# A decoder layer on eight cores: first feed-forward block of two token groups run as one slot of twelve tiles

### What is the reference?

```python
x = x + 0.5 * (silu(h @ wg) * (h @ wu)) @ wd      # h = rmsnorm(x); first feed-forward, 1024 -> 2816 -> 1024
z = rmsnorm(x) @ w_in                             # -> q | k | v | u | gv  (1792 columns)
ya = sink_attend(rope(q), rope(k), v)             # sliding window of 128, learned sinks
yg = gelu(u) * (tril(w_s) @ rmsnorm(gelu(gv)) + b)   # chunks of 128
x = x + concat(rmsnorm(ya), rmsnorm(yg)) @ w_out
x = x + 0.5 * (silu(h @ wg2) * (h @ wu2)) @ wd2   # h = rmsnorm(x); second feed-forward
y = rmsnorm(x)                                    # also returned: last k, v and gv rows, updated caches
```

### What does the change do?

The first block of groups 0 and 1 becomes one slot of twelve tiles and four segments of 384 rows; the first block of group 2 follows at once, before any mixing. In the double slot the normalised rows and hidden values of tiles 6 to 11 lie in `wreg`, the buffer of w_in and w_out, which are loaded at its end. The rows of group 1, and those of group 2 after their first block, are written to memory (`aside`) and fetched back before their mixing. All 22 blocks of the first feed-forward are kept in bf16 and read back once. Filler matmuls (`keep_busy`) run between the first transposes; at the start VectorE finishes one tile before the next, and ScalarE scales tiles 3 to 5. The cache of the samples is prepared in the double slot.

```diff
-SLOTS = ((0, 0), (0, 1), (1, 0), (0, 2), (1, 1), (1, 2))
-MIX_SLOT = (1, 2, 4)
+SLOTS = ((0, 0), (0, 2), (1, 0), (1, 1), (1, 2))
+MIX_SLOT = (1, 2, 3)
-STAGED = 3
-KEEP_FROM = (1, 4)
-KEPT = range(5, 16)
+STAGED = 1
+KEEP_FROM = (0, 2)
+KEPT = (range(0, NFC), range(5, 16))
-MIX_DELAY = (6, 0, 0)
+MIX_DELAY = (6, 2, 0)
 def slot_segs(s):
+    if s == 0:
+        return ((0, 384), (384, 384), (768, 384), (1152, 384))
...
             if s == 0 and h == 0:
-                order[1], order[2] = order[2], order[1]
+                order[0:12] = [(c, si) for si in range(2) for c in range(3)] + [(0, 2), (1, 2), (0, 3), (1, 3), (2, 2), (2, 3)]
-CACHE_AT = [FIRST[STAGED] + 6 + 10 * k for k in range(CACHE_PARTS)]
+CACHE_AT = [30 + 10 * k for k in range(CACHE_PARTS)]
...
+    hT2 = wreg[:, 0:6144].rearrange("p (k q) -> p k q", k=KC)
+    hid2 = wreg[:, 14080:22528].rearrange("p (c q) -> p c q", c=HC)
...
+        def keep_busy(n):
+            for _ in range(n):
+                e.matmul(bank(7), lhsT=identb, rhs=masks[:, 1:5, :], start=True, stop=True)
...
         e.wait_ge(S["d_c0"], 32)
+        keep_busy(20)
         for j in range(3):
             norm_transpose(0, j)
+            keep_busy((18, 3, 6)[j])
         for u in range(NU):
+            if u == 1:
+                norm_transpose(0, 3)
             if u == 2:
-                for j in range(3, GT):
-                    norm_transpose(0, j)
+                norm_transpose(0, 4)
+                norm_transpose(0, 5)
...
         load_gu(0)
         prep_rsqrt(0, 0)
+        prep_rsqrt(0, 1)
         load_gu(1)
-        prep_rsqrt(0, 1)
         prep_rsqrt(0, 2)
-        for j in range(3, GT):
-            prep_rsqrt(0, j)
+        prep_rsqrt(0, 3)
         load_gu(2)
+        prep_rsqrt(0, 4)
+        prep_rsqrt(0, 5)
...
-            if 44 <= u < 68 and (u - 44) % 3 == 0:
-                load_w_in((u - 44) // 3)
-            if 68 <= u < 92 and (u - 68) % 3 == 0:
-                load_w_out((u - 68) // 3)
+            if D1[0] <= u < D1[0] + 21 and (u - D1[0]) % 3 == 0:
+                load_w_in((u - D1[0]) // 3)
+            if u == FIRST[1]:
+                load_w_in(KC - 1)
+            if FIRST[1] < u <= FIRST[1] + 16 and (u - FIRST[1]) % 2 == 0:
+                load_w_out((u - FIRST[1] - 2) // 2)
...
+        def put_aside(s, j):
+            gt, i = (j, j) if s == 0 else (tile_no(s, j), GT + j)
+            e.wait_ge(S["v_dres"], DN_NO[s, 1, j, 1] + 1)
+            e.dma_start(out=aside_d[gt - GT, :, :], in_=xres[:, i, :]).then_inc(S[f"d_aside{i - GT}"], 16)
+        def take_back(gt):
...
+            e.dma_start(out=xres[:, i, :], in_=aside_d[gt - GT, :, :]).then_inc(d_x[i], 16)
...
-        for gt in range(GT):
+        for gt in range(2 * GT):
             load_x(gt)
```

More of the change, by code:

```diff
@@ L56, in tile_no, with row_no @@
     return GT * SLOTS[s][1] + j
+def row_no(s, j):
+    return GT + j if s == STAGED else tile_no(s, j) % NX
 def make_units():
@@ L66, in make_units @@
         for h in range(2):
-            order = [(c, si) for c in range(h * HC, (h + 1) * HC) for si in range(2)]
+            order = [(c, si) for c in range(h * HC, (h + 1) * HC) for si in range(len(slot_segs(s)))]
             if s == 0 and h == 0:
-                order[1], order[2] = order[2], order[1]
+                order[0:12] = [(c, si) for si in range(2) for c in range(3)] + [(0, 2), (1, 2), (0, 3), (1, 3), (2, 2), (2, 3)]
             for c, si in order:
@@ L83 @@
 NU = len(UNITS)
+assert D1[0] == 112 and FIRST[1] == 136
 UNIT_GU = [sum(x[0] == "gu" for x in UNITS[:u]) for u in range(NU)]
-CACHE_AT = [FIRST[STAGED] + 6 + 10 * k for k in range(CACHE_PARTS)]
+CACHE_AT = [30 + 10 * k for k in range(CACHE_PARTS)]
 TAIL = 4
@@ L108, in make_preps @@
             no[s, j] = len(no)
-            if s == STAGED:
+            if s == 0 and j >= GT:
+                at[s, j] = (4, 4, 5, 6, 6, 7)[j - GT]
+            elif s == STAGED:
+                at[s, j] = D1[s - 1] + 2 + 3 * i
+            elif s == 3:
                 at[s, j] = D1[s - 1] + (0, 2, 4, 6, 8, 9)[i]
@@ L130, in make_wd_parts @@
 def make_wd_parts():
-    at = {u: (0, 0, k // 4, k % 4) for k, u in enumerate((5, 8, 11, 14, 16, 18, 19, 21))}
+    at = {u: (0, 0, k // 4, k % 4) for k, u in enumerate((14, 17, 20, 23, 28, 32, 36, 40))}
     phases = [(s, h) for s in range(len(SLOTS)) for h in range(2)]
@@ L135, in make_wd_parts @@
         nd = 2 * len(slot_tiles(s))
-        start = FIRST[s] + 2 * HC if h == 0 else D1[s]
+        start = FIRST[s] + len(slot_segs(s)) * HC if h == 0 else D1[s]
         for k in range(4):
@@ L168, in make_ring @@
         x = UNITS[u]
+        if u == 1:
+            take_prep(0, 3)
         if u == 2:
-            for j in range(3, GT):
-                take_prep(0, j)
+            take_prep(0, 4)
+            take_prep(0, 5)
         if x[0] == "gu":
@@ L256, in build_program @@
     dmask_d = din("dmask", [64, 64], BF16)
-    keep_d = nc.dram_tensor("keep", [2, HC, P, 2048], BF16, kind="Internal").ap()
+    keep_d = nc.dram_tensor("keep", [2, NFC, P, 2048], BF16, kind="Internal").ap()
+    aside_d = nc.dram_tensor("aside", [2 * GT, P, DM], F32, kind="Internal").ap()
     scr_d = nc.dram_tensor("scr", [P, 6176], BF16, kind="Internal").ap()
@@ L344, in kept_count @@
         q = NFC * s + c
-        return sum((NFC * t + k) % 3 == q % 3 and NFC * t + k <= q for t in KEEP_FROM for k in KEPT)
+        return sum((NFC * t + k) % 3 == q % 3 and NFC * t + k <= q for i, t in enumerate(KEEP_FROM) for k in KEPT[i])
     def bank(i):
@@ L353, in x_row, with hT_cols, hid_cols @@
     def x_row(s, j):
-        if s == STAGED and j > 0:
-            return staging[(j - 1) % 3]
-        return xres[:, tile_no(s, j) % NX, :]
+        if s == STAGED:
+            return staging[j % 3]
+        return xres[:, row_no(s, j), :]
+    def hT_cols(a, b):
+        return hT2[:, :, a - TOK:b - TOK] if a >= TOK else hT[:, :, a:b]
+    def hid_cols(c, a, b):
+        return hid2[:, c, a - TOK:b - TOK] if a >= TOK else hid[:, c, a:b]
     def pe_program(e):
@@ L387, in gate_up @@
                     i = e.matmul(ps[:, b, 0:w], lhsT=gus[q % 3][:, half + kc * 128: half + (kc + 1) * 128],
-                                 rhs=hT[:, kc, st:st + w], start=(kc == 0), stop=(kc == KC - 1))
+                                 rhs=hT_cols(st, st + w)[:, kc, :], start=(kc == 0), stop=(kc == KC - 1))
                 i.then_inc(S["pe_" + kind], 1)
@@ L392, in down @@
             d = DN_NO[s, h, j, m]
-            segs = slot_segs(s)
-            si = 1 if (j + 1) * P > segs[1][0] else 0
+            si, last_si = (sum((k + 1) * P > g[0] for g in slot_segs(s)) - 1 for k in (j, j - 1))
             first = j == slot_tiles(s)[0]
-            newseg = first or (si == 1 and j * P <= segs[1][0])
+            newseg = first or si != last_si
             cols = 64 if tile_no(s, j) == LAST else P
@@ L405, in down @@
                     e.wait_ge(S["v_hid"], gu_no(s, h * HC + HC - 1, si) + 1)
-                i = e.matmul(ps[0:cols, b, :], lhsT=hid[:, c, j * P:j * P + cols], rhs=wds[m][:, c, :],
+                i = e.matmul(ps[0:cols, b, :], lhsT=hid_cols(c, j * P, j * P + cols), rhs=wds[m][:, c, :],
                              start=(c == 0), stop=(c == HC - 1))
@@ L616, in setup @@
         def setup(u):
-            if u == 4:
+            if u == SETUP_C + 1:
                 e.wait_ge(S["v_setup"], 1)
@@ L667, in prep_sum @@
             f, g = SLOTS[s]
[L668 to L671, removed]
+            if s == STAGED:
+                e.wait_ge(S[f"d_st{j % 3}"], 16 * (j // 3 + 1))
             elif f == 0:
@@ L678, in prep_sum, with prep_scale @@
             square_sum(("prep", s, j), x_row(s, j), DM, 16 + n % 8)
+        def prep_scale(s, j):
+            n = PREP_NO[s, j]
+            e.wait_ge(S["p_rp"], n + 1)
+            e.wait_ge(S["pe_nt"], n - 1)
+            e.activation(out=xsp[n % 2][:, :], in_=x_row(s, j), func=AF.Identity,
+                         scale=stat[:, 16 + n % 8:17 + n % 8]).then_inc(S["v_xsp"], 1)
         def fin_sum(s, j):
@@ L696, in mix_sum @@
         def mix_sum(gt):
-            s = MIX_SLOT[gt // GT] - 1
-            e.wait_ge(S["v_dres"], DN_NO[s, 1, gt % GT, 1] + 1)
+            if gt < GT:
+                e.wait_ge(S["v_dres"], DN_NO[0, 1, gt, 1] + 1)
+            else:
+                e.wait_ge(d_x[gt % NX], 48 if gt < NX else 32)
             if gt >= 2:
@@ L879, in act_program @@
             prep_sum(0, j)
+            if j == 4:
+                prep_scale(0, 3)
+        prep_scale(0, 4)
         for u in range(NU + TAIL):
+            if u == 1:
+                prep_scale(0, 5)
             if u < NU and UNITS[u][0] == "gu":
@@ L932, in fin_scale @@
             n = FIN_NO[s, j]
[L933 removed]
+            row = xres[:, row_no(s, j), :]
             if n == 0:
@@ L959, in residual @@
             rows = 64 if gt == LAST else P
-            xr = xres[0:rows, gt % NX, m * 512:(m + 1) * 512]
```

(111 more changed lines are left out.)

59 lines of the change are left out of this document (29 added, 30 removed).

### What did one profiled run look like?

The page is one execution under the profiler, slowest core; times in us unless marked ns, Lnnn a source line. Parts: engine busy times, 40 slices in busy tenths (PEclk is TensorE's granted clock), DMA queues, the critical chain, the costliest instruction groups (busy, mean ns, idle before and its releaser), DMA issues.

```text
span 1296.3 us, 24252 instructions; the slowest of 8 cores (1283.5 to 1296.3 us)
## 1 busy us (share of the span) xinstructions
PE 1242.4 (96%) x8221; PEld 711.8 (55%) x8221; DVE 686.5 (53%) x1276; ACT 378.3 (29%) x762; POOL 291.6 (22%) x433
## 2 busy tenths in 40 slices
PE   3999899999999999999999999999999999999997
PEld 2555555554555466556645646555555555555663
DVE  4433445445666656666656434555655655733344
ACT  2110121233443234434432202314433433310112
POOL 2110112222222313333323101112322311311102
PEclk9999999999999999999989999999999999999999
DMA  7696997992455355324558848547843662663452
GB/s 178 106 156 118 179 164 117 163 212 50 88 90 107 49 95 106 60 48 78 108 134 199 247 102 156 101 68 142 166 106 70 129 145 34 150 160 91 89 98 98
DMA packets 51310, 154.28 MB, mean 119 GB/s; under 512 B 6296, under 2 KB 9752, under 8 KB 51032
## 3 DMA queue, kind: packets, MB, share of 16 engines
q0 software_dynamic: 35136, 109.59, 49.6%
q1 hardware_dynamic: 15768, 42.97, 9.7%
q10 hardware_dynamic: 288, 0.18, 0.1%
HBM read 228.14 MB, written 24.65 MB: 195 GB/s over the span
## 4 chain that ended last, share of the span: by engine, by line
PE 88%; DMA 7%; issue 2%; DVE 2%; ACT 1%; POOL 0%; DVEq 0%; SPq 0%; ACTq 0%; POOLq 0%
PE ps L387 46%; PE ps L406 24%; PE ps L429 8%; PE ps L578 5%; DMA gus<-wgu 4%; PE ps L374 1%; DMA xres<-xin 1%; PE ps L481 1%; PE ps L568 1%; DMA keep<-gus 1%; PE ps L423 1%; DMA PT<-xin 1%; PE ps L493 1%; PE ps L467 0%; POOL stat L1271 0%
## 5 line engine op out<-in xcount | busy, mean ns | idle before, releaser
L387 PE MATMUL ps<-hT,gus 128*128 128x384 bf16 (+1 forms) x4224 | 683.7, 321 | 15.8 <-DMA gus<-wgu 11.4
L387 PEld LDWEIGHTS ps<-hT,gus 128*128 128x128 bf16 x4224 | 413.5, 99 | 264.6 <-issue 35.6
L406 PE MATMUL ps<-wds,hid 128*128 128x512 bf16 (+1 forms) x1540 | 348.2, 381 | 0.0
L693 ACT ACTIVATE th<-ps 128x384 f32<-128x384 f32 (+1 forms) x264 | 124.7, 472 | 600.9 <-PE ps L387 598.9
L945 DVE SCALAR_TENSOR_TENSOR th<-th,ps 128x384 f32<-128x384 f32 (+1 forms) x264 | 140.0, 530 | 259.8 <-ACT th L693 259.5
L406 PEld LDWEIGHTS ps<-wds,hid 128*128 128x128 bf16 (+1 forms) x1540 | 149.4, 99 | 172.1 <-issue 6.7
L1271 POOL TENSOR_TENSOR stat<-stat,mhalf 128x1 f32<-128x1 f32 x121 | 81.8, 676 | 469.7 <-DVE stat L901 455.1
L968 DVE SCALAR_TENSOR_TENSOR xres<-ps,xres 128x512 f32<-128x512 f32 x140 | 96.6, 690 | 154.2 <-PE ps L406 154.0
L954 DVE TENSOR_TENSOR hid<-ps,th 128x384 bf16<-128x384 f32 (+1 forms) x264 | 141.5, 536 | 42.3 <-PE ps L387 29.7
L1260 POOL DMA_DIRECT2D gus<-wgu x110 | 60.9, 553 | 322.0 <-PE ps L387 285.7
L429 PE MATMUL ps<-wreg,hTm 128*128 128x512 bf16 (+1 forms) x552 | 115.4, 352 | 0.0
(11 more groups left out here) (104 smaller groups left out, 619.1 us busy)
## 6 DMA issues: line engine op xcount, KB each, us to landing
gus<-wgu POOLq DMA_DIRECT2D x110, 512.0 KB, 6.8
wds<-wd POOLq DMA_DIRECT2D x72, 384.0 KB, 6.9
keep<-gus SPq DMA_DIRECT2D x22, 512.0 KB, 7.3
gus<-keep POOLq DMA_DIRECT2D x22, 512.0 KB, 4.5
xres<-xin SPq DMA_DIRECT2D x18, 512.0 KB, 7.9
yout<-xres SPq DMA_DIRECT2D x17, 512.0 KB, 5.0
wds<-wd POOLq DMA_DIRECT2D x24, 256.0 KB, 7.1
wreg<-win POOLq DMA_DIRECT2D x8, 448.0 KB, 11.0
```

The lines of the kernel that those rows point to most:

```text
L387: i = e.matmul(ps[:, b, 0:w], lhsT=gus[q % 3][:, half + kc * 128: half + (kc + 1) * 128], rhs=hT[:, kc, st:st + w], start=(kc == 0), stop= ...
L406: i = e.matmul(ps[0:cols, b, :], lhsT=hid[:, c, j * P:j * P + cols], rhs=wds[m][:, c, :], start=(c == 0), stop=(c == HC - 1))
L693: e.activation(out=th[n % 2][:, 0:w], in_=ps[:, RING_NO["g", n] % 3, 0:w], func=AF.Tanh, scale=0.5).then_inc(S["a_th"], 1)
```

### How fast was the old version?

| what | value |
|---|---|
| time, median of 3 (lowest, highest) | 1298.35 us (1293.52, 1299.62) |
| profiled execution: time, span of its slowest core | 1298.06 us, 1296.3 us |
| spans of the 8 cores | 1283.5 to 1296.3 us |
| busy: TensorE, VectorE, ScalarE, GpSimd | 1242.4, 686.5, 378.3, 291.6 us |
| granted TensorE clock, mean of the slowest core | 0.985 |
| gate-up matmuls (L387), down matmuls (L406) | 683.7 us (x4224), 348.2 us (x1540) |
| all waits of TensorE of 0.7 us or more in total, beside those below | 9.4 us for ScalarE's `yan`, 1.8 us for issue, 0.7 us for VectorE's `th` |
| moved by the core's DMA engines | 154.28 MB, mean 119 GB/s |

### What was expected?

TensorE, busy 96% of the span, was taken to bound the kernel. Some 15 us from weight waits and clock plus 8 us at the start, less 6 us of new waits, gave a 17 us gain: 1281 us, from 1270 to 1295.

### Did it help?

The kernel needs nearly the same time, 0.45% more.

The changed kernel takes 1301.81 us (median; 1299.48 to 1304.52) against 1296.16 us for the kernel before, timed beside it: a ratio of 1.0045, interval 1.0032 to 1.0058. The change costs 0.45%, some 5.8 us. Runs of either kernel in which cores were disturbed are left out of this ratio. The profiled execution has a span of 1298.5 us, its slowest core is core 4, and the cores lie between 1288.9 and 1298.5 us.

A forecast was written before the change was run, and what follows sets the result against it.

The forecast's parts named there:

- storing aside, fetching back, w_in and w_out crowd the end of the double slot, 2 us: At the end of the double slot, these transfers were to crowd each other and cost 2 us in new waits.
- raise the clock (80 matmuls at 57 ns less: 4.6 us): At the start, filler matmuls were to raise TensorE's clock, making 80 gate-up matmuls 57 ns faster each, 4.6 us.
- VectorE earlier at the first rows: At the start, VectorE was to reach the first rows earlier; no size of its own, part of some 8 us.
- some 8 us together: Gain at the start from fillers, VectorE reaching the first rows earlier, and two gaps of 1.8 us mostly closing.
- the 4.5 us wait and its 3.5 us of clock: Near 150 us, TensorE's 4.5 us wait for weights and about 3.5 us of slow clock were to go.
- half of the rest: About half of the other 6.9 us of gate and up weight waits was to go, with about as much clock loss.
- Third weight block: In the double slot, this block is issued late and needed by the third unit: a new wait of 3 us.
- The wait for chunk 3: Chunk 3 cannot load before chunk 0 has finished: a new wait of 1 us.
- The strongest way to the other side: After the double slot, four or five new 4.5 us waits, each with 3.5 us of clock; near 1310 us; slower 0.07.

### Why was the prediction wrong?

Forecast was a gain of 17 us, to 1281 us; measured was a loss of 5.8 us. The double slot does bring its gain, but two losses outweigh it: a late table in the third slot, 12.3 us, and the fillers at the start, 7.0 us. Neither was in the sum with its size.

- **Main cause: one small load behind a standing queue.** Rows put aside must be stored before others are fetched into their place, and the fetches were put into SyncE's program between the stores. At the end of the second slot SyncE stood there three times, 10.2 us in all. The rope table of the first tile of the next mixing stands behind in the same program: it was issued at 639.2 us, 9.7 us after TensorE had begun the unit that asks for it (629.5 us), and then took 18.6 us to land. VectorE idled 12.3 us for it, TensorE 11.8 us on the slowest core (5.4 to 14.1 on the eight, 9.4 on the mean), and then TensorE worked about 5.5 us at the lower of its clock levels. Asking for that one table eight units earlier, nothing else changed, brought the kernel from 1.0045 of the time before to 0.995, 12.3 us; issuing it from ScalarE's program, which reached the same unit 18.7 us earlier than SyncE had in the changed kernel, brought the same (0.9952), with all the other transfers left in place. That the lateness of this table costs the 12 us is shown; how much of it is the late issue and how much the long landing among the other transfers is not. The prediction had "storing aside, fetching back, w_in and w_out crowd the end of the double slot, 2 us". That step failed in place, kind and size: the end of the double slot ran without idle time (TensorE busy for all of 215 to 430 us), the loss came one slot later, and it came through the order of one engine's program, which the prediction did not look at.
- **The start: the step with the wrong sign.** The prediction had fillers that "raise the clock (80 matmuls at 57 ns less: 4.6 us)" and VectorE earlier at the first rows, "some 8 us together". The fillers do make the first matmuls fast: the first 16 for gate and up take 2.76 us on the slowest core, and 4.26 without fillers. But twenty of them stand ahead of the first transposes, 6.2 us, and the others between the transposes, so that the first gate-up matmul starts at 28.0 us on the mean of the cores instead of 21.1. Without the fillers it starts at 21.4 us and the kernel is 7.0 us faster, though the first 16 matmuls are then 1.4 to 2.5 us slower. The prediction charged 80 slow matmuls to a lack of fillers. In the kernel before, the first 32 were slow on all cores while the trace gives a granted clock of 1.00 (20.5 to 27.6 us on the slowest core); the next 48 were slow on six cores, there with a granted clock of 0.50 to 0.66 (33 to 38 us), behind two idle times of 1.8 us. Slow matmuls of this second kind come in the changed kernel too, behind waits, with fillers as without, so the fillers at the start did not save them. VectorE's new order of the first three tiles, tried without fillers, makes no difference that the timing shows; which of the 47 fillers cost the time was not tested.
- **Tiles 6 to 11: a cost left out.** In the kernel before, these six tiles were normalised and transposed behind down projections, where nothing waited. The double slot needs them at its seventh unit, and their preparation makes waits of 1.6, 3.4, 1.7 and 1.7 us. With the other two losses undone, moving the transposes of four of the six tiles one unit earlier gave 7.0 us more.
- **Weights: right in kind.** The prediction had "the 4.5 us wait and its 3.5 us of clock" go, and half of the rest, some 15 us. The stretch of 135 to 170 us is now full and at full clock, and the waits for weights fell from 9.9 to 3.5 us a core; those for `yan`, which were not forecast, from 9.5 to 6.4. With the late table and the start undone, the change takes 0.9904 of the time before, a gain of 12.4 us, in which the cost of tiles 6 to 11 is still contained; with four of those transposes moved as well it takes 0.985, a gain of 19.4 us. An estimate of the 12.4 us: TensorE's waits fell from 44.2 to 38.2 us a core, 6 us, and its mean granted clock rose from 0.991 to 0.996, at most some 7 us. The 3.5 us of clock beside the 4.5 us wait was read too high. A mean clock of 0.90 over 35 us counts the idle time as well; the 66 matmuls behind that wait took 13.2 us instead of the 10.8 us that they need at 163 ns, a loss of 2.4 us, and the mean clock of the stretch was below 1.00 on three of the eight cores only.
- **Third weight block: right.** 3 us were forecast, and 2.6 us is its wait at 39 us on the slowest core. On five cores the 48 matmuls behind it were 1.4 to 1.7 us slower as well, which was not forecast. The wait for chunk 3 (1 us) did not come: its first 32 matmuls, at 78.4 us on the slowest core, follow the unit before them without idle time.
- **The strongest way to the other side** was named as a crowd of transfers making four or five waits for weights. The time did end on that side, but by one wait of another kind.

On the queues, the Trainium skill, page "DMA: Bandwidth & Descriptors", section "Issuing engines are not separate DMA queues", says that issuing from several engines saves only the time that the sequencer takes to issue, usually small beside the transfer. Here what the second engine saved was not small, because SyncE's program held three waits for stored rows, 10.2 us, ahead of the table; with the table moved to ScalarE's queue the kernel was about 12 us faster, its shorter landing included. The same page, section "Queues, rings and completion order", has each issuing engine's transfers in rings of their own, taken in ring order; the table landed 4.7 us after its issue by ScalarE, and 18.6 us after its issue by SyncE behind rows, which fits, but the two were not issued at the same moment, so no run here shows that the ring is the reason.

### What carries over to other kernels?

When a transfer with a wait is put into an engine's program, look at everything that stands behind it in that program, above all small loads whose unit comes soon, and ask for them first or from another engine; the wait list of the busy engine will name the last link of the chain, not the load. Fillers for the clock pay only if they delay nothing that others wait for: here twenty of them ahead of the first transposes held up TensorE and VectorE alike. When moving one step, see too when each engine's program reaches it: ScalarE came to the same unit 18.7 us before SyncE. When a block of work is made larger, ask also what used to be prepared in the shadow of the old boundary.

### What was not expected of the hardware?

The granted clock fell to 0.50 during the 11.8 us of idle time and stayed there for about 5 us of full work, so the wait cost some 2.7 us more than its length. At the start, without fillers, the first 16 gate-up matmuls took 4.26 us and the next 16 took 2.76 us (slowest core), though TensorE had done only three groups of transposes in the 11 us before them; the trace gives a granted clock of 1.00 for both, so its clock column does not show this slow start. Matmuls that are slow at 0.50 came behind idle times of 1.8 to 11.8 us, and not on every core: after the same wait of 3.4 us, the 16 matmuls took 2.76 us on four cores and 4.4 to 5.3 us on the other four (fillers left out, table asked for early). A load of 64 KB took between 1.8 and 18.6 us to land within one execution.
